# Convolution taps in pieces beside values and attention; output, cross-query and cross-output weights whole, in twelve places

**Profiler page.** How to read it: one execution, slowest core, us unless ns; L and a number is a source line. 1 busy time by engine, 2 the same in 40 slices (tenths; PEclk the granted TensorE clock), 3 DMA queues, 4 the chain that set the end, 5 groups by cost and what they waited for, 6 DMA issues and landing times.

```text
span 1005.7 us, 15226 instructions; the slowest of 8 cores (995.2 to 1005.7 us)
## 1 busy us (share of the span) xinstructions
PE 902.6 (90%) x5857; PEld 853.1 (85%) x5857; DVE 584.0 (58%) x995; ACT 416.0 (41%) x754; POOL 615.0 (61%) x344
## 2 busy tenths in 40 slices
PE   4889799999999999999999980889878998999996
PEld 4869799999999999999889970665577787999996
DVE  5889864754755665575832399043285556544434
ACT  6454435434434434434643110154453444444342
POOL 3566568667667767767766299830173445766760
PEclk9899999999999999999999995799897977999998
DMA  8456124124134124223354200358353224656650
GB/s 255 143 161 174 42 85 126 44 84 126 43 85 126 50 79 124 66 84 124 98 177 147 75 1 0 116 164 244 123 212 133 84 106 147 239 209 243 220 220 31
DMA packets 36451, 125.99 MB, mean 125 GB/s; under 512 B 5089, under 2 KB 7649, under 8 KB 35265
## 3 DMA queue, kind: packets, MB, share of 16 engines
q1 hardware_dynamic: 35012, 118.32, 36.9%
q10 hardware_dynamic: 1239, 5.42, 1.7%
q0 software_dynamic: 128, 1.28, 0.5%
HBM read 118.83 MB, written 6.17 MB: 124 GB/s over the span
## 4 chain that ended last, share of the span: by engine, by line
PE 62%; DVE 17%; issue 11%; DMA 3%; ACT 3%; POOL 2%; DVEq 0%; SPq 0%; ACTq 0%; POOLq 0%
PE ps L549 13%; PE ps L551 13%; PE ps L550 13%; PE ps L886 8%; PE ps L1015 5%; PE ps L889 3%; DMA pb<-in_prompt_bias 2%; DVE rs L1752 1%; DVE x L1501 1%; DVE rs L1423 1%; DVE sqt L1529 1%; DVE hl L1436 1%; DVE hx L1758 1%; DVE h L1758 1%; DVE hf L1448 1%
## 5 line engine op out<-in xcount | busy, mean ns | idle before, releaser
L1870 POOL TENSOR_TENSOR wl<-raw,wh 128x1024 fp32r<-128x1024 f32 (+1 forms) x170 | 438.9, 2597 | 219.0 <-ACT wh L1043 218.5
L1043 ACT CAST wh<-raw 128x1024 fp32r<-128x1024 f32 (+1 forms) x170 | 167.9, 995 | 139.0 <-issue 55.9
L549 PE MATMUL ps<-hh,wh 128*128 128x300 f32 (+2 forms) x464 | 143.1, 308 | 4.4 <-DVE hf L1491 4.4
L551 PE MATMUL ps<-hl,wh 128*128 128x300 f32 (+2 forms) x464 | 143.2, 309 | 0.0
L550 PE MATMUL ps<-hh,wl 128*128 128x300 f32 (+2 forms) x464 | 143.1, 308 | 0.0
L1870 POOL TENSOR_TENSOR wl<-wsum,wh 128x1024 fp32r<-128x1024 f32 x40 | 99.0, 2484 | 71.6 <-ACT wh L1043 71.6
L549 PE MATMUL ps<-hidh,wh 128*128 128x300 f32 x352 | 107.5, 306 | 1.8 <-DVE x L1501 1.2
L886 PE MATMUL ps<-h,wh 128*128 128x368 f32 x352 | 106.3, 369 | 3.2 <-DVE h L1758 3.2
L551 PE MATMUL ps<-hidl,wh 128*128 128x300 f32 x352 | 105.8, 300 | 0.0
L550 PE MATMUL ps<-hidh,wl 128*128 128x300 f32 x352 | 105.4, 299 | 0.0
L549 PE MATMUL ps<-hsumh,wh 128*128 128x300 f32 x320 | 96.1, 300 | 1.1 <-issue 1.1
(11 more groups left out here) (254 smaller groups left out, 1947.6 us busy)
## 6 DMA issues: line engine op xcount, KB each, us to landing
raw<-in_split SPq DMA_DIRECT2D x170, 512.0 KB, 5.0
wd<-in_direct SPq DMA_DIRECT2D x22, 512.0 KB, 4.4
pb<-in_prompt_bias SPq DMA_DIRECT2D x12, 281.2 KB, 8.1
Kc<-in_cache_k SPq DMA_DIRECT2D x4, 640.0 KB, 9.9
Vc<-in_cache_v SPq DMA_DIRECT2D x5, 512.0 KB, 8.8
x<-in_xT SPq DMA_DIRECT2D x4, 600.0 KB, 14.0
perm<-in_conv_places POOLq DMA_DIRECT2D x1, 1249.5 KB, 13.0
out_kT<-kT ACTq DMA_DIRECT2D x1, 1200.0 KB, 8.8
```

What stands on the lines that cost most here:

```text
L549: pe.matmul(out, w_hi, a_hi, start=first, stop=False, skip_group_check=more)
L551: return pe.matmul(out, w_hi, a_lo, start=False, stop=last, skip_group_check=more)
L1043: act.copy(wh[:, u % SLOTS, ks], src).then_inc(hi_done, 1)
L1870: pool.tensor_tensor(wl[:, u % SLOTS, ks], src, wh[:, u % SLOTS, ks].bitcast(F32), ALU.subtract).then_inc(lo_done, 1)
```

**Starting point.**

| | us |
|---|---|
| median of 3 runs (lowest to highest) | 1008.94 (1007.21 to 1036.93) |
| profiled execution | 1007.51 |
| its span, slowest core (core 6) | 1005.7 |
| spans of the 8 cores | 995.2 to 1005.7 |
| TensorE matmul busy | 902.6 (90%) |
| VectorE busy | 584.0 (58%) |
| ScalarE busy | 416.0 (41%) |
| GpSimd busy | 615.0 (61%) |
| granted TensorE clock, mean of core 6 | 0.946 |

**Computes.**

```python
q, k, v, u = project_in(rmsnorm(yp, mix_norm), w_in)
o_a = merge_by_denominator([dilated_branch_prompt(q, k, v, slopes, wdw, dil) for (wdw, dil) in DILATED_BRANCHES])
y = conv(pad(u), conv_w) + conv_b              # 31 taps for each of 512 channels
o_b = silu(layernorm(y, conv_ln_g, conv_ln_b))
yp = yp + concatenate([o_a, o_b]) @ w_out      # "out"
q = rmsnorm(yp, xattn_norm) @ w_cq             # "cq"
p = softmax(q @ mk / 16)
yp = yp + (p @ mv) @ w_co                      # "co"
yp = ffn_half_step(yp, ffn2_norm, ffn2_gate, ffn2_up, ffn2_down)
```

**Change tried.**

- The 24 weight tiles of `out`, `cq` and `co` leave the list of split tiles. They are loaded whole into twelve places: the twelve that `raw`, `wh` and `wl` make up together (`keep.end` stands behind them). TensorE multiplies them as float32 with float32 activations of 184 columns, and the steps that made and added low parts for them go away, on ScalarE, VectorE and GpSimd. The first four go out once the last split tile is consumed, eight behind the attention's cache transfers, the rest as places come free.
- The second feed-forward's split tiles start with `co`: the high part of its first one waits for the first `co` tile, the low part for the fifth.
- VectorE runs the 124 taps in pieces: 12, then 5 after each of the low parts of value tiles 1, 2 and 3, 45 once the keys are scaled, 3 in each of ten attention steps, 16 behind the steps and 6 behind the sample's mask.
- The layer norm of the convolution, from its mean to its variance, moves from ahead of attention to its end. GpSimd's sample convolution moves from behind the second key tile to behind the last split tile.

```diff
-         + [(n, w) for n in ("out", "cq", "co") for w in range(KT)]
...
+WHOLE = [(n, w) for n in ("out", "cq", "co") for w in range(KT)]
...
+    whole = at(keep.end - 3 * 4 * SLOTS * KT * P, "whole", [P, 3 * SLOTS, KT, P])
...
-    mix = at(MIXED, "mix", [P, KT, 2, T2], F32R)
...
-    hx = cro("hx", [P, KT, 2, T2], F32R)
+    hx = cro("hx", [P, KT, T2])
     cq = cro("cq", [P, KT, T2])
-    co = cro("co", [P, KT, 2, T2], F32R)
+    co = cro("co", [P, KT, T2])
...
+    def whole_tile(n, w):
+
+        i = WHOLE.index((n, w))
+        part, slot, turn = i // SLOTS % 3, (OWN_UNITS + i) % SLOTS, i // (3 * SLOTS)
+        if part == 0:
+            return whole[:, slot], (raw_full[slot], 16 * (raws_in(slot) + turn + 1))
+        n = (part - 1) * SLOTS + slot
+        return whole[:, SLOTS + n], (x_mem_whole_in[n], 16 * (turn + 1 + (n < 2 + 2 * NC)))
...
+    TAPS_U, TAPS_K, TAPS_V, TAPS_STEP, TAPS_LAST = 12, 5, 72, 3, 6
...
+        def load_whole(n, w):
+            i = WHOLE.index((n, w))
+            if i < SLOTS:
+                sp.wait_ge(lo_done, OWN_UNITS)
+            elif i < 3 * SLOTS:
+                sp.wait_ge(S("v_done"), CT)
+            else:
+                before, j = WHOLE[i - 3 * SLOTS]
+                sp.wait_ge(S(f"{before}_done"), j + 1)
+            tile, (arrived, _) = whole_tile(n, w)
+            sp.dma_start(tile.rearrange("p k n -> p (k n)"), I["whole"][i]).then_inc(arrived, 16)
...
+        for w in range(4):
+            load_whole("out", w)
...
-        for m in range(SLOTS):
-            load(LOAD_AT["out", 0] + SLOTS + m)
-
+        for w in range(4, KT):
+            load_whole("out", w)
+        for w in range(4):
+            load_whole("cq", w)
...
-        pe.wait_ge(S("conv"), NCONV)
-        pe.wait_ge(S("sconv"), 1)
-        for c in range(CT):
-            mm = pe.matmul(ps[:, 6, 0:T2], ones[:], y[:, c], start=(c == 0), stop=(c == CT - 1))
-        mm.then_inc(S("ln_mean"), 1)
-
...
-        pe.wait_ge(S("ln_sq"), 1)
-        for c in range(CT):
-            mm = pe.matmul(ps[:, 7, 0:T2], ones[:], ysq[:, c], start=(c == 0), stop=(c == CT - 1))
-        mm.then_inc(S("ln_var"), 1)
...
+        pe.wait_ge(S("conv"), NCONV)
+        pe.wait_ge(S("sconv"), 1)
+        for c in range(CT):
+            mm = pe.matmul(ps[:, 3, 0:T2], ones[:], y[:, c], start=(c == 0), stop=(c == CT - 1))
+        mm.then_inc(S("ln_mean"), 1)
...
+        pe.wait_ge(S("ln_sq"), 1)
+        for c in range(CT):
+            mm = pe.matmul(ps[:, 3, 0:T2], ones[:], ysq[:, c], start=(c == 0), stop=(c == CT - 1))
+        mm.then_inc(S("ln_var"), 1)
...
-            split_tile(name, w, ps[:, w % banks, 0:2 * T2], src, taken if w == 0 else None
-                       ).then_inc(S(f"{name}_done"), 1)
+            tile, there = whole_tile(name, w)
+            pe.wait_ge(*there)
+            for k in range(KT):
+                if taken and w == 0:
+                    pe.wait_ge(S(taken), k + 1)
+                mm = pe.matmul(ps[:, w % banks, 0:T2], tile[:, k], src[:, k], start=(k == 0),
+                               stop=(k == KT - 1))
...
-        for i, (c, j) in enumerate(conv_ops):
+        def conv_taps(begin, end):
+            for i in range(begin, end):
+                conv_tap(i, *conv_ops[i])
+
...
+        conv_taps(0, TAPS_U)
+        for j in range(1, CT):
+            dve.wait_ge(lo_done, SPLIT_AT["v", j] + 1)
+            conv_taps(TAPS_U + TAPS_K * (j - 1), TAPS_U + TAPS_K * j)
+        dve.wait_ge(S("k_scaled"), NC * CT)
+        conv_taps(TAPS_U + TAPS_K * (CT - 1), TAPS_V)
+
...
+            if n < NSTEP - 2:
+                conv_taps(TAPS_V + TAPS_STEP * n, TAPS_V + TAPS_STEP * (n + 1))
+        conv_taps(TAPS_V + TAPS_STEP * (NSTEP - 2), NCONV - TAPS_LAST)
...
+        conv_taps(NCONV - TAPS_LAST, NCONV)
...
-        def residual(name, gain, dst, part):
+        def residual(name, lo=None):
 
             def lo_and_sum(w):
-                dve.wait_ge(S(f"{part}_hi"), w + 1)
-                dve.scalar_tensor_tensor(out=dst[:, w, 1], in0=x[:, w, 0:T2], scalar=vecs[:, gain + w:gain + w + 1],
-                                         in1=dst[:, w, 0].bitcast(F32), op0=ALU.mult, op1=ALU.subtract
-                                         ).then_inc(S(f"{part}_lo"), 1)
+                if lo is not None:
+                    lo(w)
                 if 1 <= w < KT - 1:
                     own_add(name, w)
 
             for w in range(KT):
                 dve.wait_ge(S(f"{name}_done"), w + 1)
-                add_half(x[:, w, 0:T2], ps[:, w % 4, 0:T2])
-                dve.tensor_tensor(x[:, w, 0:T2], ps[:, w % 4, T2:2 * T2], x[:, w, 0:T2], ALU.add
+                dve.tensor_tensor(x[:, w, 0:T2], ps[:, w % 4, 0:T2], x[:, w, 0:T2], ALU.add
                                   ).then_inc(S(f"{name}_out"), 1)
                 if w:
                     lo_and_sum(w - 1)
             lo_and_sum(KT - 1)
 
+        def h2_lo(w):
+            dve.wait_ge(S("h2_hi"), w + 1)
+            dve.scalar_tensor_tensor(out=h2[:, w, 1], in0=x[:, w, 0:T2], scalar=vecs[:, G_FFN2 + w:G_FFN2 + w + 1],
+                                     in1=h2[:, w, 0].bitcast(F32), op0=ALU.mult, op1=ALU.subtract
+                                     ).then_inc(S("h2_lo"), 1)
+
         def own_inverse(name):
             dve.wait_ge(*own_norm(name, "std", 1))
             inverse(rs2[:], rs2[:])
...
-        residual("out", G_X, hx, "hx")
+        residual("out")
...
-            dve.wait_ge(S("first_part"), w + 1)
-            add_half(cq[:, w], ps[:, w % 4, T2:2 * T2])
-            dve.tensor_tensor(cq[:, w], cq[:, w], rs2[:], ALU.mult).then_inc(S("cq_out"), 1)
+            dve.wait_ge(S("cq_done"), w + 1)
+            dve.tensor_tensor(cq[:, w], ps[:, w % 4, 0:T2], rs2[:], ALU.mult).then_inc(S("cq_out"), 1)
...
-        for k in range(KT):
-            part = slice(TS if k < CT else 0, T2)
-            pool.wait_ge(S("mix_hi"), k + 1)
-            pool.tensor_tensor(mix[:, k, 1, part], mixT[:, k, part], mix[:, k, 0, part].bitcast(F32), ALU.subtract
-                               ).then_inc(S("mix_lo"), 1)
-
...
-        for u in range(OWN_UNITS + SLOTS, SPLIT_AT["co", 3]):
-            lo_part(u)
...
-        for u in range(SPLIT_AT["co", 3], NSPLIT):
+        for u in range(OWN_UNITS, NSPLIT):
             lo_part(u)
```

More of the change, by code:

```diff
@@ L206 @@
 SPLIT_AT = {u: i for i, u in enumerate(SPLIT)}
-OWN_UNITS = SPLIT_AT["out", 0]
+OWN_UNITS = SPLIT_AT["gate2", 0]
 def decoder_layer(nc, I, O):
@@ L357, in decoder_layer @@
     direct_full = [S(f"direct_full{i}") for i in range(DSLOTS)]
+    x_mem_whole_in = [S(f"x_mem_whole_in{i}") for i in range(2 * SLOTS)]
     hi_done, lo_done = S("hi_done"), S("lo_done")
@@ L369, in freed, with raw_arrived @@
                 "k": (S("k_done"), NC * (j + 1)), "v": (S("v_done"), j + 1), "q": (S("q_done"), j + 1),
-                "a": (S("ag_done"), 2 * j + 1), "g": (S("ag_done"), 2 * j + 2), "out": (S("out_done"), j + 1),
-                "cq": (S("cq_done"), j + 1), "co": (S("co_done"), j + 1), "gate2": (S("gu2_done"), 2 * j + 1),
+                "a": (S("ag_done"), 2 * j + 1), "g": (S("ag_done"), 2 * j + 2), "gate2": (S("gu2_done"), 2 * j + 1),
                 "up2": (S("gu2_done"), 2 * j + 2)}[n]
+    def raw_arrived(m):
+        return raw_full[m % SLOTS], 16 * (m // SLOTS + 1 + (2 if m >= LOAD_AT["gate2", 0] else 0))
     def source(u):
@@ L383, in source, with raws_in @@
         ks = slice(KT // 2 if which == "second" else 0, KT)
-        return raw[:, m % SLOTS, ks], (raw_full[m % SLOTS], 16 * (m // SLOTS + 1)), ks
+        return raw[:, m % SLOTS, ks], raw_arrived(m), ks
+    def raws_in(slot):
+        return (LOAD_AT["gate2", 0] - slot + SLOTS - 1) // SLOTS
+    def whole_tile(n, w):
[5 more added lines that the diff above has]
+        return whole[:, SLOTS + n], (x_mem_whole_in[n], 16 * (turn + 1 + (n < 2 + 2 * NC)))
     steps = [(c, b) for c in range(CT) for b in range(QBLOCKS)]
@@ L436, in gain_of @@
             return vecs[:, self.gain + k:self.gain + k + 1]
-    NM = Norm(0, memT, [(0, NMEM)], lambda c, k: (S(f"mem_in{k // 4}"), 16), G_MEM, mh, ml, 4)
-    N1 = Norm(1, x, CHUNKS, lambda c, k: (S(f"x_in{2 * c + k // 4}"), 16), G_FFN1, hh, hl, 6)
+    NM = Norm(0, memT, [(0, NMEM)], lambda c, k: (x_mem_whole_in[k // 4], 16), G_MEM, mh, ml, 4)
+    N1 = Norm(1, x, CHUNKS, lambda c, k: (x_mem_whole_in[2 + 2 * c + k // 4], 16), G_FFN1, hh, hl, 6)
     NI = Norm(1 + NC, x, CHUNKS, lambda c, k: (S("down_added"), FINAL_DOWN + c * KT + k + 1), G_MIX, hh, hl, 0)
@@ L461, in load @@
                 sp.wait_ge(lo_done, LAST_USE[m - SLOTS] + 1)
+            if LOADS[m] == ("gate2", 0):
+                sp.wait_ge(S("cq_done"), KT)
             sp.dma_start(raw[:, m % SLOTS].rearrange("p k n -> p (k n)"), I["split"][m]
@@ L483, in _ @@
             sp.dma_start(memT[:, 4 * half:4 * half + 4], I["memT"][:, 4 * half:4 * half + 4]
-                         ).then_inc(S(f"mem_in{half}"), 16)
```

(82 more changed lines are left out.)

38 lines of the change are left out of this document (4 added, 34 removed).

**Outcome.** Faster: a run takes 5.6% less time than it did.

| | before | after |
|---|---|---|
| median, us | 1008.08 (4 runs) | 959.49 (4 runs) |
| lowest, us | 1006.23 | 948.91 |
| profiled execution, us | 1007.51 | 951.83 |
| its span, slowest core | 1005.7 (core 6) | 950.0 (core 7) |
| TensorE / VectorE / ScalarE / GpSimd busy, us | 902.6 / 584.0 / 416.0 / 615.0 | 892.0 / 539.4 / 390.4 / 517.3 |

The ratio of after to before is 0.944, with a 95% interval of 0.9411 to 0.9468: the kernel is 5.6% faster. In two of the four timed executions of the changed kernel (967.14 and 989.33 us) some cores were granted a lower clock than the rest; they lift the median above the ratio and are left out of the ratio.

A forecast was written before the change was run, and what follows sets the result against it. TensorE should set the time but starves, its values waiting for GpSimd beside VectorE's unbroken taps. Terms: 40 - 5 + 8 + 3.5 + 5 = 51.5 us off 1007.5, giving 956 us, range 938 to 976.

The forecast's parts named there:

- The starved values: Value tiles: with taps in groups around GpSimd's subtractions, 59.9 us should shrink to 3 x 6.7 = 20, 40 us back.
- The cost in attention: In and behind the twelve attention steps: about 52 moved taps and the layer norm at attention's end, charged 5 us.
- Both reasons given: For attention's 5 us: taps, some 1.3 us in each of ten steps, mostly under bias-transfer waits; layer norm at the end.
- The whole weights: Without low parts: output projection 8 us back (to about 22.5), co 3.5, query norm and cross-attention between them 5.
- The way to the other side: Attention steps wait, GpSimd's sample convolution starves, whole products at low clock cost some 50 us more: 1010 us, held unlikely.

**Why the prediction was right, and which term of it was mis-sized.**

The prediction was 956 us with a range of 938 to 976; the median is 959.49 us, and the profiled execution took 951.83. The terms of the forecast summed to 51.5 us; the spans of the slowest cores are 55.7 us apart.

**The starved values, forecast at 40 us back.** This is the main cause of the gain. The trace before shows one GpSimd subtraction of 48.36 us beside VectorE's convolution taps; in the changed kernel it takes 2.38 us and the four value tiles 28.0 us instead of 67.7, 39.7 less. With the taps put back into one run and all else left changed, the subtraction took 48.24 us again, TensorE waited 29.5 us for it, the values took 59.9 us, and core 0 took 978.2 us instead of 948.4. Of the 39.7 us, about 7 belong to the other move on GpSimd: its 10 us of sample convolution no longer stand between two low parts (values of 67.3 us on core 0 with it there, 59.9 without, taps unbroken in both). And not all of it is waiting: TensorE's two waits made 33.8 us, and the other 5.9 are two value tiles that took 10.0 and 9.8 us instead of 7.0, at granted clocks of 0.69 and 0.71, after TensorE had stood still. The forecast put a value tile at 6.7 us and the end of the first at 599.3, where the trace has 7.0 and 598.7; the two errors, 0.9 us over three tiles and 0.6, nearly cancel.

**What holds GpSimd up.** The page "SBUF — State Buffer" of the Trainium skill says in its section "Who interferes with whom" that a VectorE instruction with two SBUF inputs contends with a GpSimd instruction that reads SBUF, and in its section "SBUF: two separate sides" that whichever starts first has the shared ports for its whole instruction and the other fully blocks. The trace agrees as to the kind of contention, and in both directions: beside GpSimd subtractions of 2.4 us, VectorE's low part of 184 columns, 0.40 us alone, took up to 2.49 us, while its addition out of PSUM stayed at 0.35. It doesn't agree as to the length. By that rule alone, as I read it, the waiting subtraction would have had its turn at the end of the tap under way, taps being 0.44 us apart, and not behind more than a hundred of them; there the measurement decides. The forecast went by the measured 48 us, so its step held.

**The cost in attention, forecast at 5 us.** Measured 5.4 between the slowest cores, 3.2 between the means of all eight. Both reasons given hold in part: the 30 taps among the twelve steps hide under waits (35.7 us from the first scores to the sample's scores, 35.4 before), and the cost is at the end. From the sample's scores to the output projection it took 28.1 to 29.8 us before, 30.4 to 32.0 with the taps unbroken and out of attention but the layer norm still behind it, and 31.5 to 33.1 after. So the late norm and what stands with it cost about 2 us and the last taps about 1; the rest of the 5.4 is within what the cores differ by.

**The whole weights, forecast at 16.5 us (8 in the output stage, 3.5 in co, 5 between).** Measured: 9.3, 4.7 and 5.5 + 2.1, with 1.2 in the second feed-forward behind them, 22.8 in all. The direction was right, and this term was sized too small. The product of whole float32 was put at 0.34 us, from twelve records with their last end among them, and takes 0.314 over 88 in a row; and the stretch from the output norm to the first cross scores lost 5.5 of its 15.3 us with TensorE at a granted clock of 1.00 instead of 0.72 and VectorE's products with the norm no longer beside GpSimd (0.35 us each or less, 2.04 to 2.12 before). A float32 product costs TensorE more than the split one did, 0.314 against 0.28 us; the stage is faster because TensorE wasn't what it waited for: VectorE's low parts were, up to 2.49 us each beside GpSimd instead of 0.40. No run kept all else and changed the weights alone, so these shares are read from the stages; the higher clock has a part in them that stays open.

**What the sum left out.** It treated the values' 40 us as gained by the breaks alone. They are not: with the taps in pieces in the kernel before, but all ahead of attention, the values took 28.0 us and TensorE then waited 30.8 us for the taps, or on three cores 28 us for the sample convolution; the ratio was 0.9902 (0.9844 to 0.996). The forecast came out right since the change does both.

**The way to the other side** (1010 us, GpSimd's sample convolution starving in its turn and the whole products at a low clock) didn't come: the sample convolution took 13.43 us instead of 6.35 beside the taps, on all eight cores, with nothing waiting for it, and the output projection ran at a granted clock of 1.00. Its first half was a real danger, though: with the taps in pieces in the kernel before, the sample convolution was shut out for 46 us on three of eight cores, and attention waited for it.

**What to carry to other kernels.**

When one instruction of an engine lasts many times its usual time, look at what its neighbour runs without a break in that stretch, and place pauses in the neighbour's program, tied to the semaphore of the work that must get in. Then look for the next wait before counting the gain: the freed stage is worth only what lies between it and the next thing due. A costlier instruction on the busiest engine can still shorten a stage that another engine's auxiliary work was pacing.

**What the hardware showed that I had not expected.**

A GpSimd instruction that meets a dense stream on VectorE is either served at once or shut out until the stream pauses, and which of the two happens differs between cores running the same program in the same execution. Taps 0.44 us apart beside 31 small GpSimd multiplications: 12.7 us on five cores, 56 to 58 us on three. The same 31 behind the last value tile's low part, with the taps in pieces in the kernel before: 13.5 us on five cores, 46 us on three. Taps of another form, with one tensor input, beside a subtraction: 2.6 us on six cores, 38 us on two. In the run with all taps unbroken one core of eight got in midway, after 21.6 us, just as VectorE passed from one pair of channel tiles to the next:

```profile
591.15 21.60 POOL L1879 TENSOR_TENSOR wl<-raw,wh 128x1024 fp32r<-128x1024 f32 x1 [14.44 <-ACT wh L1082]
612.71 1.79 POOL L1894 TENSOR_TENSOR kT<-kT,rs 128x300 f32<-128x300 f32 x2
614.46 2.48 POOL L1879 TENSOR_TENSOR wl<-raw,wh 128x1024 fp32r<-128x1024 f32 x1
```

Once in, GpSimd kept its turns for as long as its instructions followed one another closely (low parts of 2.5 us beside taps, on all eight cores behind a single break). After a pause it could be shut out again: on five cores that had served it, a low part that came behind a pause of 4.6 us waited some 29 us. A pause alone doesn't decide it either, since beside the one-tensor taps on six cores the low parts that came after pauses of about 2 us took 2.5 to 3.3 us. What decides it, perhaps how the request falls between two taps, stays open, as does why taps that read one tensor shut it out as well.
